# Attention and convolution step on 8 cores: row squares, gathers and taps in another order

### What does this kernel compute?

```
xn = rms_norm(x, norm_w)
z  = xn @ w_in          # q, k, v (3 groups x 4 heads x 64), GLU value/gate, branch gates ga, gb
q, k = rms_norm(q), rms_norm(k)                 # per head
u  = ua * sigmoid(ub)
# branch A, per group (window, dilation) = (128,1), (512,4), (2048,16)
o, lse = window_attn(q, k, v, window, dil)      # prompt rows and sample rows
a  = sum(softmax(lse over groups) * o) @ w_att
# branch B
c  = causal_dwconv(u, w) + b                    # 31 taps per channel, 1024 channels
cb = silu(layer_norm(c)) @ w_conv_out
h  = sigmoid(ga) * a + sigmoid(gb) * cb
x  = x + h @ w_out
x  = x + (silu(g) * up) @ w_down                # [g, up] = rms_norm(x) @ w_gate_up
```

### Which lines change?

Taps: one more in each step of the last group's keys (12 for 11, and 4 for 2 at the third), and in the steps from `U_GA` a count for each. Row squares go to other steps of ScalarE, number 2 ahead of `probs(0)` at `U_GA + 2`, and the last two with their roots at `U_GA + 7`. VectorE does all eight gathers at `U_PX`, ahead of `sample_max`. The sample's exponential, the transposes of its probabilities (`turn_sample`) and their copies come one or two steps later, the last taps and the sum for `ln_mean` one step earlier, and the layer norm's square ahead of the first `vt` copy.

```diff
@@ -152,10 +152,11 @@
 
 def taps_in(s):
 
-    for to, n in ((KT, 0), (12, 2), (U_Q, 1), (U_K0, 1), (U_V0, 2), (U_GB, 8), (U_K1, 2), (U_V1, 7), (U_K2, 8), (U_GA, 11), (U_PX, 5)):
+    if s >= U_GA:
+        return {U_GA: 8, U_GA + 1: 2, U_GA + 2: 7, U_GA + 3: 3, U_GA + 4: 5, U_GA + 5: 2, U_GA + 6: 5, U_GA + 7: 4, U_PX: 3}.get(s, 2)
+    for to, n in ((KT, 0), (12, 2), (U_Q, 1), (U_K0, 1), (U_V0, 2), (U_GB, 8), (U_K1, 2), (U_V1, 7), (U_K2, 8), (U_GA, 12)):
         if s < to:
-            return n if s != U_K2 + 2 else 2
-    return 3
+            return n if s != U_K2 + 2 else 4
 
 
 def build(nc, a):
@@ -738,10 +739,10 @@
                 attend(0)
             if u == U_PX:
                 sample_scores()
-            if u == U_PX + 6:
-                turn_sample()
             if u == U_PX + 7:
                 ln_mean()
+            if u == U_VT:
+                turn_sample()
             if u == U_VT + 1:
                 add_values(0)
                 turn_new()
@@ -909,24 +910,38 @@
                     m0 = M_OWN - KF[g]
                     A.copy(kout[:, g, :, OWN:OS], kT[g][:, :, :, m0 + MO])
                     A.copy(kout[:, g, :, 0:OWN].rearrange("p x (r m) -> p x r m", r=NR), kT[g][:, :, :, m0:m0 + MO]).then_inc(s_kout, 1)
+            if s == U_GA + 1:
+                row_squares(1)
             if s == U_GA + 2:
+                row_squares(2)
                 probs(0)
+            if s == U_GA + 3:
+                row_squares(3)
             if s == U_GA + 4:
                 probs(1)
+                row_roots(0, 4)
+            if s == U_GA + 5:
+                row_squares(4)
             if s in (U_GA + 6, U_GA + 7):
                 pair = s - U_GA - 6
                 act.wait_ge(s_PT, pair + 1)
                 A.copy(pt[:, 12 * pair + 4:12 * pair + 12, :], ps[:, 5:7, :].rearrange("p b (x q) -> p (b x) q", q=P)).then_inc(s_pta, 1)
-            for i in {U_GA: (0,), U_GA + 3: (1, 2), U_GA + 5: (3,), U_GA + 6: (4,), U_GA + 7: (5,), U_PX: (6,), U_PX + 1: (7,)}.get(s, ()):
-                row_squares(i)
-            if s == U_GA + 5:
-                row_roots(0, 4)
-            if s == U_PX + 1:
+            if s == U_GA:
+                row_squares(0)
+            if s == U_GA + 6:
+                row_squares(5)
+            if s == U_GA + 7:
+                row_squares(6)
+                row_squares(7)
                 row_roots(4, NXP)
-            if s == U_PX + 3:
+            if s == U_PX + 4:
                 act.wait_ge(s_smax, 1)
                 A.activation(prow[:, :], prow[:, :], ACT.Exp, bias=ssum[0:64, 1:2], scale=SCALE, accum_out=ssum[0:64, 2:3]).then_inc(s_sP, 1)
-            if s == U_PX + 7:
+            if s == U_VT:
+                act.wait_ge(s_lcen, 1)
+                act.wait_ge(s_ut, 1)
+                A.activation(lsq[:, :, :], conv[:, :, :], ACT.Square).then_inc(s_lsq, 1)
+            if s == U_VT + 1:
                 act.wait_ge(s_sPT, 1)
                 act.wait_ge(s_pst0, 1)
                 for x in range(2):
@@ -935,10 +950,6 @@
                         src = bass.AP(src.tensor, src.offset + 34 * x, [src.ap[0], [64, sets], [NH, DS], [1, 2]])
                         last = A.copy(to[:, :, 8 * x:8 * x + 8].rearrange("p s (d i) -> p s d i", i=2), src)
                 last.then_inc(s_spt, 1)
-            if s == U_VT + 1:
-                act.wait_ge(s_lcen, 1)
-                act.wait_ge(s_ut, 1)
-                A.activation(lsq[:, :, :], conv[:, :, :], ACT.Square).then_inc(s_lsq, 1)
             if s == U_CO:
                 act.wait_ge(s_vt, 1)
                 A.copy(vs[:, 2, :], ps[0:DS, 4, 0:GW]).then_inc(s_vs, 1)
@@ -1202,18 +1213,23 @@
                 V.tensor_copy(pt[:, 12 * pair:12 * pair + 4, :], ps[:, 4, :].rearrange("p (x q) -> p x q", q=P)).then_inc(s_ptd, 1)
             if s == U_PX:
                 dve.wait_ge(s_pta, 2)
-                dve.wait_ge(s_xproot, 4)
-                for i in range(4):
+                for i in range(NXP):
+                    if i % 4 == 0:
+                        dve.wait_ge(s_xproot, i + 4)
                     gather(i)
             if s == U_PX + 1:
                 sample_max()
                 one = ident[:, :]
                 V.tensor_reduce(quarters[:, :], bass.AP(one.tensor, one.offset, [one.ap[0], [1, DS * NH], [32, 4]]), AX_X, ALU.add).then_inc(s_quarters, 1)
-            if s == U_PX + 2:
-                dve.wait_ge(s_xproot, NXP)
-                for i in range(4, NXP):
-                    gather(i)
-            if s == U_PX + 4:
+            if s == U_PX + 5:
+                for _i in range(len(TAP_ORDER) - taps_done):
+                    tap(taps_done)
+                    taps_done += 1
+                dve.drain()
+                dve.wait_ge(s_ut, 1)
+                V.tensor_tensor(lsq[:, 0:4, :], conv[:, 0:4, :], conv[:, 4:8, :], ALU.add)
+                fold_lsq((2, 1)).then_inc(s_cfold, 1)
+            if s == U_PX + 6:
                 dve.wait_ge(s_sP, 1)
                 m = 64
                 V.reciprocal(ssum[0:m, 3:4], ssum[0:m, 2:3])
@@ -1234,14 +1250,6 @@
                     last.then_inc(s_qblk, 1)
             if s == U_K2 + 2:
                 sample_conv()
-            if s == U_PX + 6:
-                for _i in range(len(TAP_ORDER) - taps_done):
-                    tap(taps_done)
-                    taps_done += 1
-                dve.drain()
-                dve.wait_ge(s_ut, 1)
-                V.tensor_tensor(lsq[:, 0:4, :], conv[:, 0:4, :], conv[:, 4:8, :], ALU.add)
-                fold_lsq((2, 1)).then_inc(s_cfold, 1)
             if s == U_VT:
                 dve.wait_ge(s_lmean, 1)
                 V.tensor_tensor(conv[:, :, :], conv[:, :, :], over_tiles(ps[:, 6, 0:OS]), ALU.subtract).then_inc(s_lcen, 1)
```

### What did one profiled run look like?

How to read it: one execution, slowest core, us unless ns; L and a number is a source line. 1 busy time by engine, 2 the same in 40 slices (tenths; PEclk the granted TensorE clock), 3 DMA queues, 4 the chain that set the end, 5 groups by cost and what they waited for, 6 DMA issues and landing times.

```text
span 359.9 us, 7749 instructions; the slowest of 8 cores (354.2 to 359.9 us)
## 1 busy us (share of the span) xinstructions
PE 349.2 (97%) x3132; PEld 337.1 (94%) x3132; DVE 191.7 (53%) x555; ACT 115.5 (32%) x236; POOL 7.5 (2%) x13
## 2 busy tenths in 40 slices
PE   8999999999999999999959999999999999999997
PEld 8899999999999999977849899999999999999997
DVE  1337789998999999989682215432222222210000
ACT  2424477544644323537743730130000000000000
POOL 0000020000000000000210000000000000000000
PEclk9999999999999999999998999999999999999999
DMA  7999999589979593299987178888888988889940
GB/s 191 308 334 342 344 335 321 177 270 322 320 156 222 136 240 125 79 310 316 249 254 216 66 245 292 249 288 280 308 295 287 300 290 301 256 258 308 296 143 15
DMA packets 24603, 90.38 MB, mean 251 GB/s; under 512 B 2852, under 2 KB 4388, under 8 KB 24168
## 3 DMA queue, kind: packets, MB, share of 16 engines
q1 hardware_dynamic: 24424, 89.41, 79.8%
q10 hardware_dynamic: 144, 0.48, 0.6%
HBM read 88.27 MB, written 7.08 MB: 265 GB/s over the span
## 4 chain that ended last, share of the span: by engine, by line
PE 67%; DVE 20%; DVEq 6%; issue 3%; DMA 2%; ACT 1%; ACTq 0%; SPq 0%
PE ps L561 58%; DVE conv L1043 11%; DVEq L1038 4%; DMA xg<-xg 2%; DVE wlo L975 2%; DVE xs L995 2%; PE ps L574 2%; PE ps L620 1%; DVE xsq L981 1%; DVE xlo L1005 1%; DVE kT L1033 1%; PE ps L585 1%; ACT xhi L788 1%; PE ps L656 1%; PE ps L668 1%
## 5 line engine op out<-in xcount | busy, mean ns | idle before, releaser
L561 PE MATMUL ps<-nx,raw 128*128 128x132 f32 x704 | 79.5, 276 | 0.0
L561 PEld LDWEIGHTS ps<-nx,raw 128*128 128x128 f32 x704 | 79.4, 190 | 0.0
L1043 DVE SCALAR_TENSOR_TENSOR conv<-ubuf,vx,conv 128x128 f32<-128x128 f32 x240 | 71.8, 347 | 4.7
L561 PEld LDWEIGHTS ps<-xn,raw 128*128 128x128 f32 x384 | 45.5, 193 | 2.2 <-issue 1.7
L561 PE MATMUL ps<-xn,raw 128*128 128x132 f32 x384 | 46.5, 280 | 0.0
L561 PE MATMUL ps<-ax,raw 128*128 128x132 f32 x352 | 39.8, 276 | 0.0
L561 PEld LDWEIGHTS ps<-ax,raw 128*128 128x128 f32 x352 | 39.7, 190 | 0.0
L561 PE MATMUL ps<-xw,raw 128*128 128x162 f32 x256 | 36.5, 302 | 0.4 <-DVE xw L1165 0.3
L561 PEld LDWEIGHTS ps<-xw,raw 128*128 128x128 f32 x256 | 35.6, 189 | 1.1 <-issue 0.5
L533 PE MATMUL ps<-xhi,whi 128*128 128x344 f32 (+3 forms) x96 | 32.0, 333 | 0.0
L535 PE MATMUL ps<-xhi,wlo 128*128 128x344 f32 (+3 forms) x96 | 30.3, 316 | 0.0
(11 more groups left out here) (183 smaller groups left out, 454.1 us busy)
## 6 DMA issues: line engine op xcount, KB each, us to landing
raw<-weights SPq DMA_DIRECT2D x128, 512.0 KB, 5.8
raw<-xp SPq DMA_DIRECT2D x8, 512.0 KB, 8.5
kvs<-cache SPq DMA_DIRECT2D x7, 584.0 KB, 17.9
xs<-x SPq DMA_DIRECT2D x4, 896.0 KB, 13.1
raw<-weights SPq DMA_DIRECT2D x8, 384.0 KB, 4.8
kcT<-kcT SPq DMA_DIRECT2D x1, 1152.0 KB, 8.6
vc<-vc SPq DMA_DIRECT2D x1, 1152.0 KB, 12.0
kvs<-cache SPq DMA_DIRECT2D x1, 1016.0 KB, 18.9
```

What stands on the lines that cost most here:

```text
L561: mm = T.matmul(bank(u), raw[n % NRAW][:, o:o + P], x[:, k, :], start=k == 0, stop=k == nk - 1)
L1043: V.scalar_tensor_tensor(dst, src, w, dst, ALU.mult, ALU.add)
```

### What were the times without the change?

| | |
|---|---|
| time, median of 3 (lowest to highest) | 359.18 us (359.17 to 359.42) |
| profiled execution | 361.7 us, span of its slowest core (4) 359.9 us |
| spans of the cores, 0 to 7 | 357.1, 354.8, 355.6, 355.1, 359.9, 354.7, 354.2, 358.2 |
| mean granted clock of TensorE | 0.995 on cores 0, 4, 7, and 1.000 on the others |
| PE busy | 349.2 us (97%) |
| DVE busy | 191.7 us (53%) |
| ACT busy | 115.5 us (32%) |
| DVE taps (L1043) | x240, 71.8 us |

### What happened to the run time?

Change in run time: +1.2%.

The changed kernel took 363.03 and 364.37 us, against 359.17 to 359.42 us before: a ratio of 1.0124 (95% interval 1.0092 to 1.0157), or +4.4 us. In some executions the cores of a die run at a lower clock whatever the kernel (in the traced one of the changed kernel cores 2 to 5, mean clock 0.92, 378 us and more); such executions are left out of the times, and such cores of the rows and medians where it falls into the stretch compared.

The account below looks back on a forecast made before the run. TensorE was taken to set the end, so only waits added to it or taken from it count: 3.1 + 1.0 + (2.2 - 0.9) - 1.8 = +3.6 us, of which +3.4 was taken, giving 362.6 us, range 359.7 to 364.4.

Parts of the forecast that it names:

- the terms forecast: TensorE waits added or removed: 3.1 + 1.0 + (2.2 - 0.9) - 1.8 = +3.6 us, of which +3.4 was taken.
- one gain: TensorE's px units: the 1.81 us wait for the second four gathers goes on every core, -1.8 us.
- two costs: TensorE's transposes: pair 0 about 1 us late; second ones wait about 2.2 us, where they already waited 0.89 us.
- Ten taps at 0.31 us put the key norm and the scores 3.1 us later: VectorE before the last key norm has no idle time; ten more taps there delay TensorE's pair-0 scores by 3.1 us.
- The row square ahead of the first exponential costs about 1 us at the first transposes: ScalarE: row square 2 delays the first exponential to near 165.1; pair 0's transposes come about 1 us late.
- The second transposes wait 2.2 us instead of 0.9 us: TensorE's second transposes, behind late exponentials, roots and copies, wait about 2.2 us; they already waited 0.89 us.
- Gathers ahead of the sample's maximum save 1.8 us on every core: TensorE's px units: with all eight gathers ahead of that maximum, their 1.81 us wait goes on every core.
- The sum: Losses and gain on TensorE added up: 3.1 + 1.0 + (2.2 - 0.9) - 1.8 = +3.6 us, +3.4 taken.
- Core 4's stall of 3.30 us, left where it was: TensorE on core 4: the 3.30 us stall ends at no semaphore, so the change leaves it in place.
- The forecast's way to the faster side: Later stalls overlap the first delay, both old waits and core 4's 3.30 us stall go: 356.3 us; faster 0.08.

### Why was the prediction right in its total, and where its steps failed?

The prediction was 362.6 us (359.7 to 364.4), slower with a chance of 0.85. Measured were 363.03 and 364.37 us, a ratio of 1.0124 (1.0092 to 1.0157). The total lies within the range, and that is in part luck: the terms forecast make +3.6 us, the same terms as measured in the trace +5.1 us, because one term was missing (+1.1 us) and one gain was three times too large (+1.3 us), while two costs were put too high (-0.8 and -0.2 us); and the timed executions lay nearer to the forecast than the traced one.

**The main cause.** TensorE's first transposes of the probabilities start 5.15 us later, counted from the first gate unit (22.30 us, before 17.15 us), and the convolution's projection behind them 5.1 us later. In the changed kernel as it stands 4.3 us of this arise at the scores: ten more taps on VectorE ahead of the last key norm hold them up by 3.2 us, and TensorE's clock is lower behind that wait (1.1 us). The other 0.8 us is a row square on ScalarE that stands ahead of the first exponential and waits for its chunk of x. The two are redundant. With the tap counts of before put back into the changed kernel the transposes started at 22.24 us all the same, as they then waited 4.3 to 6.4 us behind the square; with that square put back alone they started at 21.50 us; with both put back, at 17.16 us. Each alone is nearly enough for the delay: added to the kernel before, the new tap counts alone brought the transposes to 21.46 us, and row squares 1 to 3 with the first roots moved alone to 22.03 us.

This accounts for the transposes, and not for the end. With both put back the projection still started 4.6 us later than before (56.03 us for 51.47 us), as other parts of the change took over: the second transposes waited 3.3 to 4.5 us for a copy that stood behind the same row square and the next one, the clock was lower behind that wait (6.1 us from the second transposes to px unit 0, before 4.4 us), and behind px unit 0 TensorE took 25.9 us for 25.3 us. No single edit brought the time back, and no run shows how much of it each part would give back with all the others undone.

**Ten taps at 0.31 us put the key norm and the scores 3.1 us later: right.** The scores started 3.20 us later, and waited 3.25 us where they had waited 0.34 us.

**What the lateness then costs: a term was missing.** The sum had nothing for the clock. Behind the 3.25 us wait the same two gate units took 4.83 us instead of 3.87 us on core 1, at a granted clock of 0.65 against 1.00 before the wait; from scores to scores this made 1.1 us in the median. With only the tap counts changed, the stretch from 157 to 161 us on core 1, behind the wait, stood at 0.50, the lower of TensorE's two levels (1.2 of 2.4 GHz). That agrees with the Trainium skill, TensorE: Matmul & The Clock Gate, What's actually happening: "the default state is throttled, and activity releases the throttle."

**The row square ahead of the first exponential costs about 1 us at the first transposes: right in mechanism, and in size for the median.** The transposes fell 0.8 us further behind in the median; the wait was 1.96, 1.14, 0 and 0 us on cores 1, 0, 6 and 7. ScalarE idled 9.77 us at the square (core 1), and for the last 4.2 us of them the exponential behind it was due. This agrees with the Trainium skill, the table of specifications at the head of TensorE: Matmul & The Clock Gate, which gives ScalarE a strictly first-in first-out queue.

**The second transposes wait 2.2 us instead of 0.9 us: too much by 0.8 us.** They waited 1.79 us, but the 0.9 us was read on core 4 alone; on the other cores it had been 1.2 to 2.5 us. The net loss was 0.5 us in the median, not 1.3 us.

**Gathers ahead of the sample's maximum save 1.8 us on every core: wrong, this is the step that failed most.** The wait went, but from px unit 0 to the convolution's projection TensorE gained only 0.5 us (24.80 for 25.33 us), and not by the gathers: with the new tap counts alone, gathers as before, the same stretch took 23.96 us. Part of the wait came back at once: with no wait among the px units, the last matmul of px unit 6 was held up by 0.68 to 2.86 us. With the taps, row squares 0 to 5 and the first roots as before, and the gathers, the sample's turn and the last two row squares as changed, the kernel was slower, by a ratio of 1.0149 (1.0106 to 1.0191): VectorE waited for the last roots, ran slower beside GpSimd and came late with the layer norm's sum (up to 4.7 us of wait), and TensorE's clock was lower behind it.

**The sum took the terms as independent: wrong in kind.** On the median core the new tap counts alone cost 2.2 us, row squares 1 to 3 with the first roots moved alone 5.7 us, and the gathers, the turn and the last two row squares 3.9 us: 11.8 us in sum, and 5.1 us together. With the scores late, less of the wait for the chunk of x is left for the transposes (0 to 2.0 us, against 4.2 to 5.1 us with the squares moved alone), so one wait hides in the other. The new taps even help the rest: the changed kernel with the old counts lost 2.5 us more up to the projection.

**Core 4's stall of 3.30 us, left where it was: it did not stay on one core.** It stood ahead of the last matmul of px unit 6, on one core of eight before the change, and on all eight afterwards. The forecast's way to the faster side took these 3.3 us off 359.2 us, and they were not in it: the traced execution with the stall took 361.7 us, 1.8 us above the span of core 4 (359.9 us), while the timed ones took 359.2 to 359.4 us, which by the same 1.8 us is an estimated span of 357.4 to 357.6 us.

**4.4 us measured, 5.1 us on the median core of the trace.** These are different executions. In the two timed ones of the changed kernel the median core spanned 359.45 and 360.0 us, in the traced one of the kernel before 355.35 us: 4.1 and 4.7 us more. The four cores that the rows of the changed kernel come from spanned 361.05 us in the median. Why executions differ by this much no run shows.

### What carries over to other kernels?

On an engine that works strictly in order, an instruction that waits for a transfer must not stand ahead of one that feeds the bottleneck: look up when its data land (here, in the traces of the two kernels, 14.5 to 17.0 us behind the first gate unit's start) before moving it up. Count filler work up to the next hand-over, not per stage; ten fillers of 0.31 us ahead of one norm cost TensorE 3.2 us, and 1.1 us more through the clock. Waits that run in parallel chains don't add, so a part judged by undoing it alone can look harmless, or even helpful, when it isn't.

### What did the runs show of the hardware?

**A stall without a semaphore that follows the loading of code.** Seven of the eight kernels (all but the one with row squares 1 to 3 moved alone) show such a stall ahead of the same matmul, the last of px unit 6: before on one core, with the new tap counts alone on two, with all gathers in front on every core of every trace. The stall took 0.25 to 3.30 us, but on all 43 cores with it a packet of 16 KB of the instruction queue had started 2.2 to 3.3 us before that matmul did, on 37 of them 2.2 to 2.55 us. On core 1 before the change, without the stall, it had started at 182.1 us, inside the wait for the gathers. The DMA view of the changed kernel, core 1, 189 to 190 us (queue, kind: packets, MB, share of 16 engines):

```profile
q8 instruction: 1, 0.02, 7.1%
```

The matmul followed at 192.25 us. The reading that fits is that the matmul waits for this load, that the run of small matmuls (32 in 1 us) comes to its code early, and that the gathers' wait had hidden it. No run moved the load itself, so this is an order in time on all cores, not a cause shown by an edit.

**VectorE was slower beside GpSimd.** With the gathers early and taps and first row squares as before, four gathers and three taps on core 0 took 2.4 and 2.7 times as long while GpSimd multiplied (1.80 and 2.75 us, otherwise 0.74 and 1.03 us); the first gathers of the same run took 0.74 us with GpSimd idle. GpSimd's two multiplications took 1.91 us each, as on core 0 before the change. It agrees with the Trainium skill, SBUF — State Buffer, SBUF: two separate sides, by which the two share a pair of ports under an exclusive lock.

**The clock after a wait differs from core to core.** With the new tap counts alone, all eight cores waited 3.2 us for the norm; seven ran slower behind it, and core 0 did not (2.56 and 3.87 us for scores and gate units, as in the kernel before). Nor is it the length of the wait alone: in the kernel before, the second transposes took 2.79 and 2.15 us for 1.50 us behind waits of 2.20 and 2.24 us (cores 0 and 7), and 1.50 us behind a wait of 2.48 us (core 2).
